# Expert outputs scaled at eviction and accumulated into the residual in HBM, in place of a gather in the last stage

**Profiler page.** One profiled execution on the slowest core, in us unless ns is written; L12 is line 12 of the kernel. 1 busy time (PEld: TensorE's weight loads), 2 busy tenths in 40 slices (PEclk: granted clock), 3 DMA queues, 4 the chain that ended last, 5 costly groups with the idle time before them and its releaser, 6 DMA issues. The chain is left out here.

```text
span 2311.3 us, 33486 instructions
## 1 busy us (share of the span) xinstructions
PE 1954.6 (85%) x10314; PEld 1651.5 (71%) x10315; DVE 1269.0 (55%) x2064; ACT 1027.9 (44%) x1882; POOL 196.9 (9%) x203
## 2 busy tenths in 40 slices
PE   5999998689999476767999589999999999999800
PEld 4888887467777376766888468788888888888700
DVE  5232231475777355554333578856546866665677
ACT  5333332455565233333222167755545756564500
POOL 0000000100000000000000011111010111111143
PEclk9999999799999678778999689999999999999955
DMA  6344432532332678774444269977565986777587
GB/s 209 109 155 153 163 145 104 132 128 79 96 113 87 153 200 218 195 223 140 145 145 178 104 247 370 356 295 284 202 263 209 370 346 230 296 299 272 203 280 270
DMA packets 224181, 471.98 MB, mean 204 GB/s; under 512 B 30000, under 2 KB 108096, under 8 KB 224144
## 3 DMA queue, kind: packets, MB, share of 16 engines
q1 hardware_dynamic: 195744, 367.20, 46.5%
q0 software_dynamic: 17312, 63.97, 7.9%
q10 hardware_dynamic: 11088, 40.38, 4.3%
HBM read 349.14 MB, written 122.34 MB: 204 GB/s over the span
## 5 line engine op out<-in xcount | busy, mean ns | idle before, releaser
L1858 DVE TENSOR_TENSOR we_lo<-w_stage,we_hi 128x1024 fp32r<-128x1024 f32 (+1 forms) x416 | 451.0, 1137 | 47.1 <-ACT we_hi L1793 41.8
L1793 ACT ACTIVATE we_hi<-w_stage 128x1024 fp32r<-128x1024 f32 (+1 forms) x416 | 377.8, 992 | 49.4 <-DMA w_stage<-in_w_gu_dram 49.3
L65 PE MATMUL ps_u<-wt_hi,xT_hi 128*128 128x512 f32 x512 | 202.7, 396 | 9.2 <-DVE wt_lo L311 9.2
L65 PE MATMUL pe_u<-we_hi,xe_hi 128*128 128x256 f32 x720 | 203.2, 282 | 3.5 <-DVE we_lo L1858 3.5
L65 PE MATMUL pc_u<-xc_hi,wc_hi 128*128 128x512 f32 (+1 forms) x416 | 168.6, 405 | 42.2 <-DVE wc_lo L713 37.5
L67 PE MATMUL ps_u<-wt_hi,xT_lo 128*128 128x512 f32 x512 | 201.0, 393 | 0.0
L66 PE MATMUL ps_u<-wt_lo,xT_hi 128*128 128x512 f32 x512 | 200.8, 392 | 0.0
L66 PE MATMUL pe_u<-we_lo,xe_hi 128*128 128x256 f32 x720 | 199.7, 277 | 0.0
L67 PE MATMUL pe_u<-we_hi,xe_lo 128*128 128x256 f32 x720 | 199.7, 277 | 0.0
L67 PE MATMUL pc_u<-xc_hi,wc_lo 128*128 128x512 f32 (+1 forms) x416 | 165.7, 398 | 0.0
L66 PE MATMUL pc_u<-xc_lo,wc_hi 128*128 128x512 f32 (+1 forms) x416 | 165.2, 397 | 0.0
(11 more groups left out here) (289 smaller groups left out, 3824.7 us busy)
## 6 DMA issues: line engine op xcount, KB each, us to landing
w_stage<-in_w_gu_dram SPq DMA_DIRECT2D x256, 512.0 KB, 9.0
w_stage<-in_w_down_dram SPq DMA_DIRECT2D x128, 512.0 KB, 11.7
s_ys<-ysb ACTq DMA_DIRECT2D x45, 512.0 KB, 8.1
s_ys<-zero_y POOLq DMA_DIRECT2D x16, 1024.0 KB, 5.3
s_kR<-res SPq DMA_DIRECT2D x40, 256.0 KB, 2.4
r_kr<-s_kR SPq DMA_DIRECT2D x16, 640.0 KB, 11.6
x_in<-in_x_dram SPq DMA_DIRECT2D x16, 512.0 KB, 3.8
wt_stage<-in_w_in_dram SPq DMA_DIRECT2D x32, 256.0 KB, 4.4
```

Source lines behind the costliest of these rows:

```text
L65: pe.matmul(out, ah, bh, start=first, stop=False)
L1793: act.activation(w_hi[:, k, c], w_stage[:, k, c], ACT.Copy).then_inc(w_hid, 1)
L1858: dve.tensor_tensor(w_lo[:, k, c], w_stage[:, k, c], w_hi[:, k, c].bitcast(F32), ALU.subtract).then_inc(w_split, 1)
```

**Old kernel.**

| what | value |
| --- | --- |
| median of 3 runs | 2313.03 us (2304.4 to 2314.01) |
| span of the profiled execution | 2311.3 us |
| TensorE busy in the span | 85% |
| TensorE busy from 1400 to 2200 us (experts) | 776.08 of 800 us, mean granted clock 0.99 |
| DMA share and rate there | 0.76, 284 GB/s |
| ScalarE, VectorE, GpSimd busy there | 471.06, 519.40, 85.63 us |
| GpSimd waiting for TensorE's turned rows there | 648.6 us in 41 waits |
| first gather of the combination to the end | 2191.55 to 2311.3 us |
| granted clock, from 1286 to 1288 us, TensorE busy | 1.00 |
| granted clock, from 1290 to 1292 us, TensorE idle since 1288 | 0.54 |
| granted clock, from 1344 to 1348 and 1348 to 1352 us, TensorE at work again | 0.50, then 0.98 |

**Computes.**

```
h = h + parallel_mixer(rmsnorm(h, norm_mix), ...)
h = h + hier_moe(rmsnorm(h, norm_ffn), ...)
return rmsnorm(h, norm_final)

# hier_moe: top-1 group, top-2 expert in it, tokens sorted by expert
def expert_block(args):
    tok, wb, e = args
    xb = xt_pad[tok]
    gate, up = jnp.split(xb @ w_gu[e], 2, axis=-1)
    yb = (jax.nn.silu(gate) * up) @ w_down[e]
    return yb.astype(f32) * wb[:, None]
y = jax.ops.segment_sum(ys, tok_buf, ...)
```

**Modification.** The weights are written to HBM by the routing stage. The table holds, for each slot, the pair that sits in it, its token as the source of the gather, and its token or a spare row as the target. In the experts stage GpSimd gathers the slot's weights (`wsl`), ScalarE scales with them as it copies the output out of PSUM, and GpSimd adds the rows to `h1` in HBM by an indirect DMA that accumulates. Each accumulation has landed before the next starts. The combination loads `h1` into sixteen buffers, normalises and stores. The zero stores to `ys` in the first stage are gone.

```diff
-                with pool.Fori(0, NT) as t:
-                    row = pool.snap((t * 2 + NE) * P)
-                    pool.wait_ge(unit, 3 * t + 12)
-                    pool.dma_start(S["ys"][bass.ds(row, 2 * P), :].rearrange("(n p) d -> p n d", p=P),
...
+                pool.wait_ge(unit, 12)
+                pool.dma_start(S["h1"][NT], zero[:, :]).then_inc(zeroed, 16)
...
+                sp.wait_ge(wt_ready, 1)
+                sp.dma_start(S["wt"].rearrange("(p n) o -> p (n o)", p=P), wt[:, :, :].rearrange("p t c -> p (t c)")).then_inc(wt_out, 16)
...
-                    pool.tensor_tensor(tok[:, :], R["slots"][:, col], none[:, :], ALU.add)
+                    pool.tensor_tensor(from_tok[:, :], R["source"][:, col], none[:, :], ALU.add)
                     pool.drain()
-                    pool.indirect_dma_start(xg[:, :], None, S["xt"], bass.IndirectOffsetOnAxis(ap=tok[:, 0:1], axis=0)
+                    pool.indirect_dma_start(xg[:, :], None, S["xt"], bass.IndirectOffsetOnAxis(ap=from_tok[:, 0:1], axis=0)
                                             ).then_inc(xg_sem, 16)
-                    pool.wait_ge(xg_sem, 16 * b + 16)
+
+                def gather_weight(b):
+                    col = slice(b, b + 1) if isinstance(b, int) else bass.ds(b, 1)
+                    pool.tensor_tensor(pick[:, :], R["which"][:, col], none[:, :], ALU.add)
+                    pool.drain()
+                    pool.indirect_dma_start(wsl[:, :], None, S["wt"], bass.IndirectOffsetOnAxis(ap=pick[:, 0:1], axis=0)
+                                            ).then_inc(wsl_sem, 16)
+
+                def scatter(b):
+                    pool.wait_ge(y_ready, b + 1)
+                    pool.tensor_tensor(to_tok[:, :], R["target"][:, bass.ds(b, 1)], none[:, :], ALU.add)
+                    pool.drain()
+                    pool.indirect_dma_start(acc, bass.IndirectOffsetOnAxis(ap=to_tok[:, 0:1], axis=0), ysb[:, :], None,
+                                            compute_op=ALU.add).then_inc(y_out, 16)
 
                 gather(0)
+                gather_weight(0)
                 with pool.Fori(1, total + 1) as b:
+                    pool.wait_ge(xg_sem, 16 * b)
                     gather(b)
-                pool.wait_ge(y_out, total * 16 + 16)
+                    pool.wait_ge(wsl_sem, 16 * b)
+                    scatter(pool.snap(b - 1))
+                    pool.wait_ge(y_out, 16 * b)
+                    gather_weight(b)
+                pool.wait_ge(xg_sem, total * 16 + 16)
+                pool.wait_ge(wsl_sem, total * 16 + 16)
...
                     act.wait_ge(down_done, b)
-                    act.wait_ge(y_out, 16 * b)
-                    act.activation(ysb[:, :], ps_y[:, :], ACT.Copy).then_inc(y_ready, 1)
-
-                def y_store(b, row):
-                    act.wait_ge(y_ready, b)
-                    act.dma_start(S["ys"][bass.ds(row, P), :], ysb[:, :]).then_inc(y_out, 16)
+                    act.wait_ge(wsl_sem, 16 * b)
+                    act.activation(ysb[:, :], ps_y[:, :], ACT.Copy, scale=wsl[:, 0:1]).then_inc(y_ready, 1)
...
+        h = [sb(f"f_h{t}", [P, D]) for t in range(NT)]
...
+                for t in range(NT):
+                    sp.dma_start(h[t][:, :], S["h1"][t]).then_inc(h_in[t], 16)
+                for t in range(NT):
                     sp.wait_ge(o_ready, t + 1)
-                    sp.dma_start(out_v[bass.ds(t, 1)].rearrange("o p d -> (o p) d"), o[u][:, :]).then_inc(o_out[u], 16)
...
+                for t in range(NT):
+                    col = slice(t, t + 1)
+                    act.wait_ge(h_in[t], 16)
+                    act.activation(sq[:, :], h[t][:, :], ACT.Square, accum_out=ssq[:, col])
                     act.drain()
...
+                for t in range(NT):
+                    dve.wait_ge(rstd_ready, t + 1)
+                    dve.scalar_tensor_tensor(out=h[t][:, :], in0=h[t][:, :], scalar=rstd[:, t:t + 1], in1=nf[:, :],
+                                             op0=ALU.mult, op1=ALU.mult).then_inc(o_ready, 1)
```

More of the change, by code:

```diff
@@ L49 @@
 NBLK = 2 * T // P + NE
-YB = NBLK + NT
 EPS = 1e-6
@@ L174, in _ @@
                 pool.wait_ge(zero_made, 1)
-                with pool.Fori(0, NT) as t:
-                    row = pool.snap((t * 2 + NE) * P)
-                    pool.wait_ge(unit, 3 * t + 12)
-                    pool.dma_start(S["ys"][bass.ds(row, 2 * P), :].rearrange("(n p) d -> p n d", p=P),
-                                   zero[:, :].rearrange("p (o d) -> p o d", o=1).to_broadcast((P, 2, D))
-                                   ).then_inc(zeroed, 16)
-                pool.wait_ge(zeroed, 16 * NT)
+                pool.wait_ge(unit, 12)
+                pool.dma_start(S["h1"][NT], zero[:, :]).then_inc(zeroed, 16)
+                pool.wait_ge(zeroed, 16)
             @block.sync
@@ L1225, in project_out_and_route @@
         iota = sb("iota", [P, P])
-        tokf = sb("tokf", [P, NT, 2])
+        codef = sb("codef", [P, NT, 2])
+        spare = sb("spare", [P, 1])
+        padf = sb("padf", [P, NBC])
+        high = sb("high", [P, NBC], I32)
+        low = sb("low", [P, NBC], I32)
+        wt = sb("wt", [P, NT, 2])
+        posi = sb("posi", [P, 2 * NT], I32)
         blki = sb("blki", [P, 2 * NT], I32)
@@ L1257, in project_out_and_route @@
         h1_out, xt_out = [sem("rt_h1_out0"), sem("rt_h1_out1")], [sem("rt_xt_out0"), sem("rt_xt_out1")]
+        wt_ready, wt_out = sem("rt_wt"), sem("rt_wt_out")
         counted, ranked, hot_ready, table_done = sem("rt_counted"), sem("rt_ranked"), sem("rt_hot"), sem("rt_table")
@@ L1274, in _ @@
                           allow_small_or_imprecise_dtypes=True).then_inc(made, 1)
-                pool.iota(tokf[:, :, :], [[P, NT], [0, 2]], base=0, channel_multiplier=1,
+                pool.iota(codef[:, :, :], [[2, NT], [1, 2]], base=1, channel_multiplier=2 * NT,
+                          allow_small_or_imprecise_dtypes=True).then_inc(made, 1)
+                pool.iota(spare[:, :], [[0, 1]], base=T, channel_multiplier=1,
                           allow_small_or_imprecise_dtypes=True).then_inc(made, 1)
@@ L1306, in _ @@
                     load_expert_slice(sp, w_gu, w_down, slice(0, 1), i, w_stage).then_inc(w_next, 16)
+                sp.wait_ge(wt_ready, 1)
+                sp.dma_start(S["wt"].rearrange("(p n) o -> p (n o)", p=P), wt[:, :, :].rearrange("p t c -> p (t c)")).then_inc(wt_out, 16)
                 sp.wait_ge(w_next, 16 * (KC + DE // P))
+                sp.wait_ge(wt_out, 16)
             @block.tensor
@@ L1445, in _ @@
                 lo(1, 1)
-                dve.wait_ge(made, 3)
+                dve.wait_ge(made, 4)
                 dve.wait_ge(par, 80)
@@ L1575, in _ @@
                 dve.drain()
-                dve.tensor_copy(R["pos"][:, :], posf[:, :])
+                dve.tensor_copy(posi[:, :], posf[:, :])
                 dve.drain()
-                dve.tensor_scalar(blki[:, :], R["pos"][:, :], 7, None, ALU.arith_shift_right)
+                dve.tensor_scalar(blki[:, :], posi[:, :], 7, None, ALU.arith_shift_right)
                 dve.drain()
@@ L1597, in _ @@
                     dve.tensor_tensor(blk_hot[:, c, :], blk_hot[:, c, :].bitcast(F32),
-                                      spread(tokf[:, :, :].rearrange("p t c -> p (t c)"), NBC), ALU.mult
+                                      spread(codef[:, :, :].rearrange("p t c -> p (t c)"), NBC), ALU.mult
                                       ).then_inc(hot_ready, 1)
@@ L1606, in _, with experts @@
                 dve.drain()
-                dve.reciprocal(R["wt"][:, :, 0], den[:, :])
+                dve.reciprocal(wt[:, :, 0], den[:, :])
                 dve.drain()
-                dve.tensor_tensor(R["wt"][:, :, 1], R["wt"][:, :, 0], e2[:, :], ALU.mult)
+                dve.tensor_tensor(wt[:, :, 1], wt[:, :, 0], e2[:, :], ALU.mult).then_inc(wt_ready, 1)
                 dve.wait_ge(table_done, 1)
-                dve.tensor_copy(R["slots"][:, :], ps_c[:, 0:NBC])
-def experts(nc, sem, K, w_gu, w_down, w_stage, S, R, norm_final, h1, nf):
+                code = R["which"]
+                dve.tensor_scalar(code[:, :], ps_c[:, 0:NBC], 1.0, 1.0, ALU.max, ALU.subtract)
+                dve.tensor_scalar(padf[:, :], ps_c[:, 0:NBC], 0.0, spare[:, 0:1], ALU.is_equal, ALU.mult)
+                dve.drain()
+                dve.tensor_scalar(high[:, :], code[:, :], 2 * NT - 2, 6, ALU.bitwise_and, ALU.logical_shift_left)
+                dve.tensor_scalar(low[:, :], code[:, :], 5, None, ALU.arith_shift_right)
+                dve.drain()
+                dve.tensor_tensor(R["source"][:, :], high[:, :], low[:, :], ALU.bitwise_or)
+                dve.drain()
+                dve.tensor_tensor(R["target"][:, :], R["source"][:, :], padf[:, :], ALU.add)
+def experts(nc, sem, K, w_gu, w_down, w_stage, S, R, norm_final, nf):
     KD = DE // P
@@ L1642, in experts @@
         none = sb("idx_zero", [P, 1], I32)
-        tok = sb("idx_tok", [P, 1], I32)
```

(88 more changed lines are left out.)

**Predicted.** Experts, bound by TensorE before, become bound by GpSimd's serial order: 2313 + 836 (experts) − 59 (last stage) + 11 = 3101 us, put at 3060 because shorter landings were likelier; range 2840 to 3300.

**Effect.** The kernel now needs 30.0% more time.

| | before | after |
| --- | --- | --- |
| median, us | 2313.52 (2304.4 to 2318.07) | 3001.69 (3000.24 to 3006.92) |
| ratio to before | | 1.2997, 95% interval 1.2967 to 1.3027 |
| span of the profiled execution, us | 2311.3 | 2999.7 |
| start of the first y copy, us | 1371.0 | 1367.4 |
| from the first to the last y copy, us (44 blocks) | 814.9, 18.5 a block | 1573.0, 35.75 a block |

The change makes the kernel 30% slower. The three stretches add up to the difference of the spans: −3.6 + 758.1 − 66.1 = +688.4 us. All of the loss is in the experts; the last stage gains 66.1 us.

The account below looks back on a forecast made before the run.

Parts of the forecast that it names:

- the new chain: Experts stage: GpSimd's order puts each block's steps in series, 37.5 us a block, 19 more in each of 44, +836 us.
- landing of the next tile's gather: Experts stage, end of each block's chain: the gather of tile b+1 takes 7.9 us to land.
- turning the tile to the end of ScalarE's copy of an output (the y copy), clock included: Experts stage, each block: turning, down and gate to the y copy's end, 14.3 us, plus 2 for the low clock.
- index add and drain before the scatter: Experts stage, GpSimd in each block: index add and drain ahead of the output's scatter, 1.9 us.
- the scatter's landing: Experts stage, each block: put at the store's 8.1 us; the accumulation may lengthen it.
- index add and drain before the next gather: Experts stage, GpSimd in each block: index add and drain ahead of tile b+1's gather, 1.9 us.
- The guess that the queues would be quieter: Experts stage: landings may be shorter as TensorE's stall leaves the queues quieter; lowest gather 4.1 us.
- The low clock: Experts stage: TensorE, idle some 17 us in each block, comes back at the low clock, 2 us a block.
- The last stage: After the experts: sixteen buffers move 16.8 MB at about 300 GB/s, 56 us and some 5 more against 120, −59 us.
- the last scatter and an unused weight gather: Between the experts and the last stage: these add about 10 us.
- Zero stores and routing: First and routing stages: dropping the zero stores changes nothing, as they lie under matmuls; routing gains about 1 us.
- The strongest way to the other side: Experts stage: gather not held behind scatter, GpSimd's work fits 18.5 us, only last stage counts, 2265 us; chance of faster 0.03.

**Why the prediction was right.**

The forecast was 3060 us with a range of 2840 to 3300; measured were 3001.69.

**What held: the new chain.** The prediction said that GpSimd's order, in which the next tile's gather waits for the landing of the block before, makes each block a serial chain, in all 37.5 us in place of TensorE's 18.5 (18.5 + 19). The trace after shows 35.75 us a block, with TensorE idle up to 18.2 us each time before it turns a tile, 680.5 us in all. That is the main cause of the outcome: with nothing changed but that GpSimd issues the next tile's gather before it waits for the block's output, the kernel took 2405.25 us in place of 3001.69; and with only the wait for the plain store's landing added behind the gather in the kernel before, that one took 2791.18 us in place of 2313.

**Sizes in the chain.** The forecast's terms add up to 39.4 us, from which it took off 1.9 as a guess that landings would be shorter. "One block" is that from 2211.68 to 2248.93 us, "mean" that of the 43 blocks that run from one gather to the next.

| term | forecast, us | one block, us | mean, us |
| --- | --- | --- | --- |
| landing of the next tile's gather | 7.9 | 4.4 | 4.3 |
| turning the tile to the end of ScalarE's copy of an output (the y copy), clock included | 14.3 + 2 | 15.5 | 16.4 |
| index add and drain before the scatter | 1.9 | 1.3 | 1.3 |
| the scatter's landing | 8.1 | 10.8 | 9.4 |
| weight gather, to the end of its issue | 3.3 | 2.0 | 2.0 |
| index add and drain before the next gather | 1.9 | 3.1 | 2.4 |

The gather was mis-sized most: 7.9 us was its landing beside the weights' loads, and in the new chain it goes out when those are done, and lands in 4.3. The guess that the queues would be quieter was made, but only as a margin. The scatter went the other way: in most blocks it goes out just as the next expert's weights are loading (339 GB/s from 2230 to 2236 us), and it adds; a scatter that only writes took 7.2 us on the mean against 9.2. The low clock was put at 2 us a block and costs 2.1 at the median, so that term held. The last term had a cause that the prediction did not see: the drain after an index add waits for the indirect DMA before it, here the weight gather. That the total came within 2% is in part luck: too much for the gather and for the index adds, too little for the scatter and for the last drain.

**The last stage.** It was put at 59 us less, with 10 us more before it for the last scatter and an unused weight gather; from the last copy to the end it is 66.1 us less instead of 49. The part ahead of the stage was near: 14.4 us from the start of the last copy to the first load (2940.4 to 2954.8) where it was 5.6 to the first gather, so 8.8 more. The stage itself takes 44.9 us in place of 119.8, which is 74.9 less and not 59. The reason given, two buffers that make each load wait for a store, is borne out by the chain of the old stage: SyncE issues a tile's load only behind the store of the tile before it in the same buffer, once every 13.4 to 13.6 us, so two tiles in that time. The term that was mis-sized is the rate, taken as about 300 GB/s. With sixteen buffers, loads and stores run at 413 to 416 GB/s; at that rate 16.8 MB take some 40 us, by this estimate, and not 56. The Trainium skill, "DMA: Bandwidth & Descriptors", section "Where 436 GB/s comes from", names 435 GB/s as the ceiling of the ports into SBUF, and about 358 for a transfer between HBM and SBUF, which is a stack's 716 shared by two cores. The 413 to 416 measured here stay below the first. They are above the second; in this case one core runs alone, and the measurement decides.

**Zero stores and routing.** The first was put at no change and the second at about +1 us; the first y copy comes 3.6 us earlier. In the other runs it started between 1364.4 and 1377.8 us, those with and those without these two parts, so nothing can be told from it but that both are small.

**The strongest way to the other side.** It was said that if GpSimd's work fitted into 18.5 us, only the last stage would count, 2265 us. With the gather moved ahead and the weight gather left out, so that all blocks are scaled with the first block's weights, the kernel took 2263.75 us. The nearness to 2265 is in part luck: from the first to the last y copy it needs 19.7 us more than before, and from there to the end 69.7 less instead of 49. With the gather moved ahead alone it did not get there, because the three landings of a pass still ran one after the other, 22.07 us a block. No run here keeps the weights and reaches TensorE's pace, so whether the change can pay in full is open.

**Why the wait stands where it does.** Each scatter waits until the one before has landed, as both may add to the row of one token. The Trainium skill, "DMA: Bandwidth & Descriptors", section "Rules for kernel authors", says that an accumulating DMA reads its destination and writes it later, so that another write to the same bytes in between is lost, and that one waits for the earlier semaphore. No run here takes that wait away; with the gather issued ahead of it and the weight gather left out, a block took 18.97 us with the wait in place, 0.45 more than in the kernel before.

**What to carry to other kernels.**

GpSimd, which issues these DMAs, looks free at 9% busy in the kernel before, but its program order is a chain: before a wait is put into its loop, write down for each DMA when its consumer needs it, and issue the one that is needed first ahead of every wait for something later. When work is moved to such an engine, compare its whole pass, landings included, with the bottleneck engine's period (here 18.5 us); below it the new work is nearly hidden (18.97 us a block without the weight gather), above it that pass sets the pace (22.07 with it). An index computed on GpSimd right before an indirect DMA brings a drain with it, and where that drain stands behind another indirect DMA, GpSimd is held until that DMA has landed.

**What the runs showed of the hardware.**

- GpSimd's drain waited for its own indirect DMAs. In the changed kernel, in all 46 cases in which the DMA before had not landed at the index add, the next went out 0.79 to 0.82 us after it had landed. With nothing under way it was 0.83 to 0.94 us from the index add to the issue. Behind a gather with a landing of 9.1 us it held the scatter for 7.32 us, to 0.8 us after TensorE had the rows; behind a weight gather with a landing of 3.8 us it took 3.42. In the old last stage, where gathers followed one another with no drain between, they went out 1.24 us apart, so it is the drain and not the issue that waits.
- An indirect DMA that adds 128 rows of 4 KB into HBM landed in 10.4 us at the median (mean 9.2), and one that only writes them in 8.9 (mean 7.2) in the same place. For the first, GpSimd's own time was 2.37 us at the median, for the second 1.76.
- A gather of 128 four-byte elements landed in 2.2 to 3.8 us, where one of 128 rows of 4 KB took 4.1 to 4.8 in the same kernel.
- TensorE, idle for 12 to 18 us in each block, resumed at a granted clock of 0.50. It was back at 1.00 some 3 us later in one block and some 6 in another, and that cost 1.2 to 2.7 us a block.
